# A convolutional MLP whose input is scaled by 1/rms once, with the three taps read from PSUM

## The chip, the core and the metric

The kernel runs on one core of a Trainium2 chip. Its engines are TensorE (matmuls; PE in the profile, PEld for the load of its stationary operand), VectorE (DVE), ScalarE (ACT), GpSimd (POOL) and SyncE (SP), which here only issues DMAs. The metric is device microseconds of one execution.

## The reference

Two transformer blocks and what lies between them are computed for 512 tokens of width 1024. The change touches the MLP of the first block:

```
h = _rmsnorm(x, ffn_norm_g[l])                    # x * g / rms(x), per token
u = einsum('bsd,df->bsf', h, w_up[l])             # 1024 -> 2 * 2816 features
u = _causal_dwconv(u, conv_w[l], conv_b[l])       # b + w0*u[s-2] + w1*u[s-1] + w2*u[s]
gate, val = split(u, 2, axis=-1)
x = x + einsum('bsf,fd->bsd', silu(gate) * val, w_down[l])
```

1/rms is one number per token. It may be multiplied in ahead of `w_up` or behind it, and must be in before the taps mix tokens.

## The kernel before

Every product is made of three matmuls: each float32 operand is held as a high half (rounded to the matmul's type) and a low half (what is left), and high x high, low x high and high x low are added in one PSUM bank. ScalarE makes the high halves, VectorE the low ones. Lines 751 to 753 are these three matmuls. Weights arrive in chunks of 1 MB in two slots; the high half of a chunk (`split_high`, L2340) and its low half (`split_low`, L1441) are each made in two pieces, and `split_high` waits until TensorE has left the slot (`ENDS[c - 2]`, L2339).

Activations lie with the features on the partitions: a tile of output is 128 features x 512 tokens, one bank. `by_feature` makes the two tiles of an up chunk, 24 matmuls each. There are four tile banks, used in turn; `next_bank` waits until the tile four before has been taken (`tile_taken`). The 22 gate and 22 value blocks of 128 features are worked in 11 pairs (the code's `granule` or `pair`) of two gate tiles, then two value tiles. After pairs 2, 4, 6, 8 and 10 comes a down product. Its first chunk is worked with k outermost over four banks:

```
for k in range(4):
    pe.wait_ge(g_ready, g_n.n + k + 1)
    for n in range(4):
        if k == 0:
            pe.wait_ge(tile_taken, first + n - 3)
```

The order on each engine is the order of the code, engine by engine; semaphores tie them together. In before, h is x times the gain only, in halves `h_hi`, `h_lo`. For each up tile VectorE takes the bank times `rstd` into `conv_u` (`take_up`, L1808), ScalarE makes `conv_y = w2 * conv_u + b` (`up`, L2585, an Identity), VectorE adds the taps w1 (L1819) and w0 (L1823), ScalarE applies Silu (L2591), VectorE multiplies gate and value (L1831), and the two halves `g_hi` (L2355), `g_lo` (L1455) go to the down product. The bank is free as soon as L1808 has read it.

Of the kernel before, what the change touches and what calls it, by code (L numbers as in the profile page):

```python
# [10 lines left out]
ALU = mybir.AluOpType  # L11
ACT = mybir.ActivationFunctionType
# [3 lines left out]
S = 512  # L16
D = 1024
KT = D // P
# [120 lines left out]
def build(nc, w, out):  # L139
# [5 lines left out]
    with ExitStack() as ctx:  # L145
# [3 lines left out]
        def sem(name):  # L149
            return ctx.enter_context(nc.semaphore(name))  # L150
# [13 lines left out]
        rstd = sb("rstd", [P, 2, S])  # L164
# [30 lines left out]
        f_z, f_a = at(12800, S), at(13312, S)  # L195
        mix_rs = row_stats[:, 0:4]
        conv_u, conv_y, conv_s = at(4096, 4, S + 2), at(6656, 4, S), at(8704, 2, S)
        gm_v, gm_u = at(0, TT, GATE), at(8192, 16, S)
        bs_all, ws_t, ws_sum, ws_stage = at(16384, 8, P), at(17408, 8, P), at(18432, 8, P), at(8192, 8, P)
        lat_q, lat_kv, lat_sq, rope_q = at(0, 3, S), at(6656, 2, S), at(4096, 5, S), at(4608, 2, S)  # L200
# [26 lines left out]
        tile_bank, s_bank, pt_bank, o_bank = bank[0:4], bank[4:6], bank[6], bank[7]  # L227
# [73 lines left out]
        y_std = sem("y_std")  # L301
        y_inv = sem("y_inv")
        y_gained = sem("y_gained")
        rope_copied = sem("rope_copied")
        rope_used = sem("rope_used")
        out_vector = sem("out_vector")
# [12 lines left out]
        def gain(name, i=0):  # L319
            c = COLUMN[name] + i  # L320
            return vec[:, c:c + 1]
# [403 lines left out]
        def _(pe):  # L725
            chunk, tile, h_n, g_n, stats = Count(), Count(), Count(), Count(), Count()
# [12 lines left out]
            def full(last):  # L739
                last.then_inc(tile_full, 1)  # L740
                tile.n += 1
# [22 lines left out]
                slot = slot_of(chunk.n)  # L764
                return [(view(w_hi, slot)[:, k, cut], view(w_lo, slot)[:, k, cut]) for k in range(n)]

            def by_feature(tiles=2, moving=None, arrive=None, first=0, pair=False, between=None):

                wait_chunk()
                for j in range(first, tiles):  # L770
                    dst = next_bank()[:]
                    parts = (range(0, 5), range(5, KT)) if j == 1 and between else (range(KT),)
                    for part in parts:
                        last = split_sum(dst, w_tiles(KT, slice(P * j, P * j + P)), moving or h_tiles(),
                                         arrive if j == 0 else None, part)
                        if part[-1] < KT - 1:
                            between()
                    full(last)
                if tiles == 2 or not pair:
                    chunk.n += 1  # L780

# [351 lines left out]
            first = tile.n  # L1133
# [36 lines left out]

            by_feature(arrive=h_n.n, between=lambda: stat(sq[:, 0, :]))
            h_n.n += KT
            by_feature()
            for n in range(5):
                for c in range(4):
                    by_feature()
                down()
            back(3, in_h=True)

# [20 lines left out]
            for half in range(2):  # L1200
                b = next_bank()
# [215 lines left out]
        def _(dve):  # L1417
# [4 lines left out]
            def keep_order(ins):  # L1422

                ins.then_inc(own, 1)
                mine.n += 1
# [6 lines left out]
            def split_low(pieces=PIECES):  # L1432

                for _ in range(pieces):
                    if low_n.n < PIECES * len(CHUNKS):
                        c, j = low_n.n // PIECES, low_n.n % PIECES
                        low_n.n += 1
                        if j == 0 or not SHARED[c]:
                            hi, lo, src = split_piece(c, j)
                            dve.wait_ge(w_hi_done, highs(c) + j + 1)  # L1440
                            V.tensor_tensor(lo, src, hi.bitcast(F32), ALU.subtract).then_inc(w_split, 1)  # L1441

            def take(fn):
# [358 lines left out]
            split_low()  # L1802
            finish_rstd(rstd[:, 0, :])

            def take_up():

                for j in range(4):
                    take(lambda b: V.tensor_tensor(conv_u[:, j, 2:], b[:], rstd[:, 0, :], ALU.mult))  # L1808
                    if j % 2:
                        split_low()  # L1810

            def gated(pair):

                def w_col(name, j):
                    return gain(name, 2 * pair + (j % 2) + 22 * (j // 2))
                for j in range(4):
                    acts.n += 1
                    dve.wait_ge(act_out, acts.n)
                    keep_order(V.scalar_tensor_tensor(conv_y[:, j, :], conv_u[:, j, 1:S + 1], w_col("conv_w1", j),  # L1819
                                                      conv_y[:, j, :], ALU.mult, ALU.add))  # L1820
                for j in range(4):
                    dve.wait_ge(own, mine.n - 3 + j)
                    V.scalar_tensor_tensor(conv_y[:, j, :], conv_u[:, j, 0:S], w_col("conv_w0", j),  # L1823
                                           conv_y[:, j, :], ALU.mult, ALU.add).then_inc(t_made, 1)
                    made.n += 1
                dve.wait_ge(t_made, made.n)
                lows_done()
                for j in range(2):
                    acts.n += 1
                    dve.wait_ge(act_out, acts.n)  # L1830
                    V.tensor_tensor(t_buf[:, j, :], conv_s[:, j, :], conv_y[:, 2 + j, :], ALU.mult).then_inc(t_made, 1)  # L1831
                    made.n += 1
# [9 lines left out]
            take_up()  # L1842
            gated(0)
            gated_low(0)
            for n in range(5):
                take_up()
                gated(2 * n + 1)
                gated_low(2 * n + 1)
                take_up()
# [464 lines left out]
        def _(act):  # L2314
# [31 lines left out]
            def taken(n=1):  # L2346

                tile.n += n
                act.wait_ge(tile_taken, tile.n)
# [226 lines left out]
            back(True, "ffn_norm_g")  # L2576
            root(rstd[:, 0, :], None, stat_bank[:], None, D)

            def up(granule):
                for j in range(4):  # L2580
                    if j % 2:
                        split_high()
                    taken()
                    c = 2 * granule + (j % 2) + 22 * (j // 2)
                    A(conv_y[:, j, :], conv_u[:, j, 2:], ACT.Identity, scale=gain("conv_w2", c),  # L2585
                      bias=gain("conv_b", c)).then_inc(act_out, 1)
                    acts.n += 1
                made.n += 4
                for j in range(2):
                    act.wait_ge(t_made, made.n - 3 + j)  # L2590
# [320 lines left out]
```

## Time and profile before

| | |
|---|---|
| time, median of 3 runs | 1955.98 us (1955.34 to 1956.61) |
| span of the profiled execution | 1955.1 us, 0.9 under that median |
| TensorE busy | 1937.1 us, 99% |
| VectorE busy | 1419.4 us, 73% |
| ScalarE busy | 854.3 us, 44% |
| GpSimd busy | 123.8 us, 6% |
| the convolutional MLP | about 449 to 804 us of the span |

Shares of busy time are means over many stages. For a change in one stage what counts is that stage's own stretch, and in it which engine waits for which.

### The profile page before, as it was taken

The numbers are of one execution on the slowest core, as the hardware profiler recorded it, in microseconds if no ns is written. First come the engines' busy times: TensorE is split into PE (matmuls) and PEld (weight loads), VectorE is DVE, ScalarE is ACT, GpSimd is POOL, SyncE is SP. The second block draws the span as 40 slices with busy tenths as digits, with TensorE's granted clock in tenths as the row PEclk, the third lists the DMA queues.
The fourth block names the chain that finished last, engine by engine and source line by source line (L and its number), as shares of the span: only waits on it lengthen the run. The fifth ranks groups of instructions, "written<-read, shape, count | busy, mean of one in ns | idle before, by whom it ended". The sixth has DMA issues, their size and how long they took to land.

```text
span 1955.1 us, 24513 instructions
## 1 busy us (share of the span) xinstructions
PE 1937.1 (99%) x9769; PEld 1623.6 (83%) x9769; DVE 1419.4 (73%) x1983; ACT 854.3 (44%) x1343; POOL 123.8 (6%) x152
## 2 busy tenths in 40 slices
PE   9999999999999999999999999999999999999998
PEld 8887777888888888888888899998877888888886
DVE  6665687568656665846477788888898778887787
ACT  5453464335333334533222444444357655444443
POOL 1001240000000000000000010000024310000000
PEclk9999999999999999999999999999999999999999
DMA  5322212212323232332322432332223132332311
GB/s 177 108 87 65 89 63 87 86 43 88 108 91 104 87 107 87 108 108 87 108 72 80 137 106 87 112 116 76 76 62 105 44 118 68 127 108 87 108 65 65
DMA packets 139826, 181.14 MB, mean 93 GB/s; under 512 B 9792, under 2 KB 98496, under 8 KB 139712
## 3 DMA queue, kind: packets, MB, share of 16 engines
q1 hardware_dynamic: 137824, 178.04, 28.3%
q8 instruction: 78, 1.28, 0.3%
q10 hardware_dynamic: 1632, 1.51, 0.2%
q14 instruction: 36, 0.29, 0.0%
q0 software_dynamic: 256, 0.02, 0.0%
HBM read 177.44 MB, written 2.10 MB: 92 GB/s over the span
## 4 chain that ended last, share of the span: by engine, by line
PE 94%; DVE 3%; ACT 1%; issue 1%; POOL 0%; ACTq 0%; DVEq 0%; POOLq 0%
PE bank L751 21%; PE bank L753 21%; PE bank L752 20%; PE bank L1293 5%; PE bank L1291 5%; PE bank L1292 5%; PE bank L915 4%; PE bank L794 2%; PE bank L796 2%; PE bank L795 2%; PE bank L907 2%; PE bank L1005 1%; PE bank L993 1%; PE bank L1220 1%; DVE w_lo L1441 1%
## 5 line engine op out<-in xcount | busy, mean ns | idle before, releaser
L751 PE MATMUL bank<-h_hi,w_hi 128*128 128x512 f32 x1384 | 546.0, 395 | 2.1 <-DVE w_lo L1441 1.2
L753 PE MATMUL bank<-h_hi,w_lo 128*128 128x512 f32 x1384 | 539.2, 390 | 0.0
L752 PE MATMUL bank<-h_lo,w_hi 128*128 128x512 f32 x1384 | 538.8, 389 | 0.0
L2340 ACT ACTIVATE w_hi<-raw 128x1024 fp32r<-128x1024 f32 (+2 forms) x207 | 203.2, 1020 | 260.6 <-PE bank L753 207.3
L751 PEld LDWEIGHTS bank<-h_hi,w_hi 128*128 128x128 f32 x1384 | 259.9, 188 | 58.6 <-issue 3.0
L752 PEld LDWEIGHTS bank<-h_lo,w_hi 128*128 128x128 f32 x1384 | 260.0, 188 | 54.5 <-issue 2.1
L753 PEld LDWEIGHTS bank<-h_hi,w_lo 128*128 128x128 f32 x1384 | 259.8, 188 | 54.5
L1441 DVE TENSOR_TENSOR w_lo<-raw,w_hi 128x1024 fp32r<-128x1024 f32 (+2 forms) x195 | 235.9, 1241 | 34.0 <-ACT w_hi L2340 33.3
L751 PE MATMUL bank<-g_hi,w_hi 128*128 128x512 f32 (+1 forms) x460 | 177.9, 387 | 1.7 <-issue 1.0
L753 PE MATMUL bank<-g_hi,w_lo 128*128 128x512 f32 (+1 forms) x460 | 172.6, 375 | 0.0
L752 PE MATMUL bank<-g_lo,w_hi 128*128 128x512 f32 (+1 forms) x460 | 172.3, 375 | 0.0
L2024 DVE TENSOR_TENSOR w_lo<-arena,w_hi 128x1024 fp32r<-128x1024 f32 x106 | 127.4, 1225 | 46.3 <-ACT w_hi L2682 46.2
L2682 ACT ACTIVATE w_hi<-arena 128x1024 fp32r<-128x1024 f32 x106 | 108.4, 1050 | 108.1 <-PE bank L753 99.0
L1503 DVE TENSOR_TENSOR resid<-bank,resid 128x512 f32<-128x512 f32 x168 | 112.0, 683 | 56.7 <-PE bank L753 55.4
L1293 PE MATMUL bank<-g_hi,w_lo 128*128 128x256 f32 x392 | 110.9, 283 | 0.0
L1292 PE MATMUL bank<-g_lo,w_hi 128*128 128x256 f32 x392 | 110.9, 283 | 0.0
L1291 PE MATMUL bank<-g_hi,w_hi 128*128 128x256 f32 x392 | 110.9, 283 | 0.0
L2682 ACT ACTIVATE w_hi<-raw 128x1024 fp32r<-128x1024 f32 x64 | 67.2, 1060 | 86.8 <-PE bank L1293 83.0
L751 PEld LDWEIGHTS bank<-g_hi,w_hi 128*128 128x128 f32 x460 | 86.6, 188 | 19.8 <-issue 4.5
L753 PEld LDWEIGHTS bank<-g_hi,w_lo 128*128 128x128 f32 x460 | 86.5, 188 | 15.9
L2420 ACT ACTIVATE arena<-bank 128x128 f32<-128x128 f32 (+3 forms) x104 | 44.6, 429 | 124.5 <-PE bank L907 124.1
L752 PEld LDWEIGHTS bank<-g_lo,w_hi 128*128 128x128 f32 x460 | 86.7, 189 | 14.3 <-issue 0.2
(304 smaller groups left out, 3216.8 us busy)
## 6 DMA issues: line engine op xcount, KB each, us to landing
raw<-w SPq DMA_DIRECT2D x32, 1024.0 KB, 5.4
arena<-w SPq DMA_DIRECT2D x32, 1024.0 KB, 5.1
raw<-w_up SPq DMA_DIRECT2D x22, 1024.0 KB, 5.2
raw<-a_w_in SPq DMA_DIRECT2D x16, 1024.0 KB, 5.3
raw<-w_in SPq DMA_DIRECT2D x11, 1024.0 KB, 5.3
raw<-w_down SPq DMA_DIRECT2D x11, 1024.0 KB, 5.0
raw<-w_mkv SPq DMA_DIRECT2D x8, 1024.0 KB, 5.2
raw<-a_w_out SPq DMA_DIRECT2D x8, 1024.0 KB, 5.1
```

What stands on the lines that cost most here:

```text
L751: nc.tensor.matmul(dst, a_hi, b_hi, start=(k == 0), stop=False)
L752: nc.tensor.matmul(dst, a_hi, b_lo, start=False, stop=False)
L753: last = nc.tensor.matmul(dst, a_lo, b_hi, start=False, stop=(k == n - 1))
L915: ins = nc.tensor.matmul(dst, a, b, start=first, stop=last)
L1291: nc.tensor.matmul(region, s_hi, m_hi, start=begin, stop=False, skip_group_check=kept)
L1292: nc.tensor.matmul(region, s_hi, m_lo, start=False, stop=False, skip_group_check=kept)
L1293: last = nc.tensor.matmul(region, s_lo, m_hi, start=False, stop=ends, skip_group_check=kept)
L1441: V.tensor_tensor(lo, src, hi.bitcast(F32), ALU.subtract).then_inc(w_split, 1)
L1503: take(lambda b: V.tensor_tensor(x[:, n, :], b[:], x[:, n, :], ALU.add))
L2024: V.tensor_tensor(b.ring(w_lo, kind, n, j), b.source(kind, n, j), b.ring(w_hi, kind, n, j).bitcast(F32), ALU.subtract).then_inc(w_split, 1)
L2340: A(hi, src, ACT.Copy).then_inc(w_hi_done, 1)
L2682: A(b.ring(w_hi, kind, n, j), b.source(kind, n, j), ACT.Copy).then_inc(w_hi_done, 1)
```

## The change

Pair 0 works as before, but while it runs VectorE makes `h_scaled = x * gain * rstd` (eight tiles), and once TensorE has passed the k-th part of h in tile 3, the last of pair 0, ScalarE rewrites `h_hi[k]` and VectorE `h_lo[k]` from it. From pair 1 on the banks hold finished u. ScalarE's Identity reads the bank, then VectorE's two taps read it, shifted by one and two tokens; the second gives it back. `take_up` is gone, and `conv_u` is used by pair 0 only.

```
@@ by_feature(..., passing=False): the second up chunk is passed k by k
+                        if passing and j == 1:
+                            if part[-1] == KT - 1:
+                                tile.n += 1
+                                last.then_inc(tile_full, 1)
+                            else:
+                                last.then_inc(h_passed, 1)
...
@@ TensorE's program
-            by_feature()
+            by_feature(passing=True)
             for n in range(5):
                 for c in range(4):
-                    by_feature()
+                    by_feature(arrive=h_n.n if n == 0 and c == 0 else None)
...
@@ VectorE
+            def take_first_up():
+                def first_up(j):
                     take(lambda b: V.tensor_tensor(conv_u[:, j, 2:], b[:], rstd[:, 0, :], ALU.mult))
+                first_up(0)
+                scale_normed(range(0, 4))
+                first_up(1)
+                split_low()
+                scale_normed(range(4, KT))
+                first_up(2)
+                for n in range(KT):
+                    low_half(h_lo[:, n, :], h_hi[:, n, :], h_scaled[:, n, :], None, h_ready)
+                first_up(3)
+                split_low()
...
+            def up_taps(pair):
+                for j in range(4):
+                    acts.n += 1
+                    dve.wait_ge(act_out, acts.n)
+                    bank_of_up = tile_bank[tile.n % 4]
+                    V.scalar_tensor_tensor(conv_y[:, j, 1:S], bank_of_up[:, 0:S - 1], w_col("conv_w1", pair, j),
+                                           conv_y[:, j, 1:S], ALU.mult, ALU.add).then_inc(tap_made, 1)
+                    taps.n += 1
+                    if j % 2:
+                        split_low()
+                    dve.wait_ge(tap_made, taps.n)
+                    take(lambda b: V.scalar_tensor_tensor(conv_y[:, j, 2:S], b[:, 0:S - 2], w_col("conv_w0", pair, j),
+                                                          conv_y[:, j, 2:S], ALU.mult, ALU.add))
...
@@ ScalarE
+            def high_of_scaled():
+                for n in range(KT):
+                    act.wait_ge(tap_made, n + 1)
+                    if n < KT - 1:
+                        act.wait_ge(h_passed, n + 1)
+                    else:
+                        act.wait_ge(tile_full, tile.n + 4)
+                    high_half(h_hi[:, n, :], h_scaled[:, n, :])
...
+                if granule == 0:
+                    split_high()
+                    high_of_scaled()
                 for j in range(4):
-                    if j % 2:
+                    if j % 2 and granule:
                         split_high()
...
+                        act.wait_ge(tile_full, tile.n + 1)
+                        src = tile_bank[tile.n % 4][:]
+                        tile.n += 1
```

VectorE in pair 0, from the reciprocal of the rms to the first taps, before (`bank,rstd` is a take, `w_lo` a piece of a weight split):

```order
L1493 RECIPROCAL rstd<-rstd 128x512 [waits std_done]
L1808 TENSOR_TENSOR arena<-bank,rstd 128x512 [waits tile_full,own]
L1808 TENSOR_TENSOR arena<-bank,rstd 128x512 [waits tile_full]
L1441 TENSOR_TENSOR w_lo<-raw,w_hi 128x1024 [waits w_hi_done] x2
L1808 TENSOR_TENSOR arena<-bank,rstd 128x512 [waits tile_full] x2
L1441 TENSOR_TENSOR w_lo<-raw,w_hi 128x1024 [waits w_hi_done] x2
L1819 SCALAR_TENSOR_TENSOR arena<-arena,vec 128x512 [waits act_out] x4
```

and the same place in the changed kernel (`resid,vec,rstd` is the scaling into `h_scaled`):

```order
L1507 RECIPROCAL rstd<-rstd 128x512 [waits std_done]
L1827 TENSOR_TENSOR arena<-bank,rstd 128x512 [waits tile_full,own]
L1842 SCALAR_TENSOR_TENSOR arena<-resid,vec,rstd 128x512 x4
L1827 TENSOR_TENSOR arena<-bank,rstd 128x512 [waits tile_full]
L1455 TENSOR_TENSOR w_lo<-raw,w_hi 128x1024 [waits w_hi_done] x2
L1842 SCALAR_TENSOR_TENSOR arena<-resid,vec,rstd 128x512 x4
L1827 TENSOR_TENSOR arena<-bank,rstd 128x512 [waits tile_full]
L1469 TENSOR_TENSOR h_lo<-arena,h_hi 128x512 [waits hi_done] x8
L1827 TENSOR_TENSOR arena<-bank,rstd 128x512 [waits tile_full]
L1455 TENSOR_TENSOR w_lo<-raw,w_hi 128x1024 [waits w_hi_done] x2
L1851 SCALAR_TENSOR_TENSOR arena<-arena,vec 128x512 [waits act_out] x4
```

The weight split behind the first two takes stands three steps later, and scalings and low halves stand ahead of the last take of the pair.

VectorE in pair 2, from its first tile to the down product's first takes (L1503), before:

```order
L1808 TENSOR_TENSOR arena<-bank,rstd 128x512 [waits tile_full] x2
L1441 TENSOR_TENSOR w_lo<-raw,w_hi 128x1024 [waits w_hi_done] x2
L1808 TENSOR_TENSOR arena<-bank,rstd 128x512 [waits tile_full] x2
L1441 TENSOR_TENSOR w_lo<-raw,w_hi 128x1024 [waits w_hi_done] x2
L1819 SCALAR_TENSOR_TENSOR arena<-arena,vec 128x512 [waits act_out] x4
L1823 SCALAR_TENSOR_TENSOR arena<-arena,vec 128x512 [waits own] x4
L1831 TENSOR_TENSOR arena<-arena 128x512 [waits act_out,g_ready,t_made]
L1831 TENSOR_TENSOR arena<-arena 128x512 [waits act_out]
L1503 TENSOR_TENSOR resid<-bank,resid 128x512 [waits tile_full] x4
```

and in the changed kernel, from the pair's second tile on:

```order
L1865 SCALAR_TENSOR_TENSOR arena<-bank,vec,arena 128x511 [waits act_out]
L1455 TENSOR_TENSOR w_lo<-raw,w_hi 128x1024 [waits w_hi_done] x2
L1871 SCALAR_TENSOR_TENSOR arena<-bank,vec,arena 128x510 [waits tile_full,tap_made]
L1865 SCALAR_TENSOR_TENSOR arena<-bank,vec,arena 128x511 [waits act_out]
L1871 SCALAR_TENSOR_TENSOR arena<-bank,vec,arena 128x510 [waits tile_full,tap_made]
L1865 SCALAR_TENSOR_TENSOR arena<-bank,vec,arena 128x511 [waits act_out]
L1455 TENSOR_TENSOR w_lo<-raw,w_hi 128x1024 [waits w_hi_done] x2
L1871 SCALAR_TENSOR_TENSOR arena<-bank,vec,arena 128x510 [waits tile_full,tap_made]
L1884 TENSOR_TENSOR arena<-arena 128x512 [waits act_out,g_ready,tile_taken]
L1884 TENSOR_TENSOR arena<-arena 128x512 [waits act_out]
L1517 TENSOR_TENSOR resid<-bank,resid 128x512 [waits tile_full] x4
```

A bank was given back by the take, the first thing done with a tile; now it is given back by the second tap (L1871), and in the second and fourth tile of a pair a weight split stands between the two taps.

ScalarE at the end of pair 2, before:

```order
L2585 ACTIVATE arena<-arena,vec 128x512 [waits tile_taken] x2
L2340 ACTIVATE w_hi<-raw 128x1024 [waits tile_full,w_loaded0]
L2340 ACTIVATE w_hi<-raw 128x1024
L2585 ACTIVATE arena<-arena,vec 128x512 [waits tile_taken]
L2591 ACTIVATE arena<-arena 128x512 [waits t_made] x2
L2340 ACTIVATE w_hi<-raw 128x1024 [waits tile_full,w_loaded1]
L2340 ACTIVATE w_hi<-raw 128x1024
L2355 ACTIVATE g_hi<-arena 128x512 [waits t_made,tile_full]
```

and in the changed kernel:

```order
L2658 ACTIVATE arena<-bank,vec 128x512 [waits tile_full] x2
L2394 ACTIVATE w_hi<-raw 128x1024 [waits tile_full,w_loaded0]
L2394 ACTIVATE w_hi<-raw 128x1024
L2658 ACTIVATE arena<-bank,vec 128x512 [waits tile_full]
L2670 ACTIVATE arena<-arena 128x512 [waits tile_taken] x2
L2394 ACTIVATE w_hi<-raw 128x1024 [waits tile_full,w_loaded1]
L2394 ACTIVATE w_hi<-raw 128x1024
L2409 ACTIVATE g_hi<-arena 128x512 [waits t_made,tile_full]
```

The order is the same; the Identity (`<-arena,vec` before, `<-bank,vec` now) waits for the full tile itself, and the weight split ahead of the last one stays there.

## Rows read from the trace of the kernel before

**Rows 1.** busy time and shares, and the granted clock in 40 slices

```profile
PE 1937.1 (99%) x9769; PEld 1623.6 (83%) x9769; DVE 1419.4 (73%) x1983; ACT 854.3 (44%) x1343; POOL 123.8 (6%) x152
...
PEclk9999999999999999999999999999999999999999
```

**Rows 2.** busy time by engine, clock, DMA share of 449 to 804 us

```profile
448.86:804.00 355.14, 354.90 (x1559) 292.10 (x1558) 229.66 (x296) 132.18 (x164) 0.00 (x0) 1.00 0.30 98
```

**Rows 3.** who waited for whom, 440 to 815: us in total, times, longest

```profile
DVE arena L1808 <- PE bank L753: 81.3, 23, 4.8
...
ACT w_hi L2340 <- PE bank L753: 78.3, 20, 9.2
```

**Rows 4.** timeline of TensorE: start us, us, engine, line, operation

```profile
460.65 0.39 PE L751 MATMUL bank<-h_hi,w_hi 128*128 128x512 f32 x1
...
466.09 0.39 PE L751 MATMUL bank<-h_hi,w_hi 128*128 128x512 f32 x1
...
471.53 0.39 PE L751 MATMUL bank<-h_hi,w_hi 128*128 128x512 f32 x1
```

**Rows 5.** groups by form: busy us, mean ns of one, idle before

```profile
L2585 ACT ACTIVATE arena<-arena,vec 128x512 f32<-128x512 f32 x44 | 35.6, 808 | 48.5 <-DVE arena L1808 48.5
...
L1819 DVE SCALAR_TENSOR_TENSOR arena<-arena,vec 128x512 f32<-128x512 f32 x44 | 30.1, 745 | 0.0
...
L1935 DVE SCALAR_TENSOR_TENSOR arena<-bank,vec,biases 128x512 f32<-128x512 f32 x16 | 11.7, 749 | 1.9 <-PE bank L1220 0.8
...
L2420 ACT ACTIVATE arena<-bank 128x512 f32<-128x512 f32 x22 | 13.2, 599 | 26.4 <-PE bank L907 26.4
...
L2355 ACT ACTIVATE h_hi<-arena 128x512 fp32r<-128x512 f32 x14 | 8.5, 638 | 10.1 <-DVE arena L1941 8.7 <-DVE arena L1831 1.4
```

**Rows 6.** timeline of VectorE behind 1/rms (x2: two in a row)

```profile
459.48 3.35 DVE L1493 RECIPROCAL rstd<-rstd 128x512 f32<-128x512 f32 x1 [0.66 <-ACT rstd L2369]
462.87 1.29 DVE L1808 TENSOR_TENSOR arena<-bank,rstd 128x512 f32<-128x512 f32 x2
465.39 2.36 DVE L1441 TENSOR_TENSOR w_lo<-raw,w_hi 128x1024 fp32r<-128x1024 f32 x2 [1.24 <-ACT w_hi L2340]
```

**Rows 7.** timeline of ScalarE, same place

```profile
463.60 0.81 ACT L2585 ACTIVATE arena<-arena,vec 128x512 f32<-128x512 f32 x1 [4.15 <-DVE arena L1808]
464.32 1.99 ACT L2340 ACTIVATE w_hi<-raw 128x1024 fp32r<-128x1024 f32 x2
```

**Rows 8.** timeline of TensorE at the first down product

```profile
515.05 0.39 PE L751 MATMUL bank<-g_hi,w_hi 128*128 128x512 f32 x1
...
517.09 0.39 PE L751 MATMUL bank<-g_hi,w_hi 128*128 128x512 f32 x1
```

**Rows 9.** timeline of VectorE there

```profile
515.25 0.69 DVE L1808 TENSOR_TENSOR arena<-bank,rstd 128x512 f32<-128x512 f32 x1 [4.75 <-PE bank L753]
516.40 2.36 DVE L1441 TENSOR_TENSOR w_lo<-raw,w_hi 128x1024 fp32r<-128x1024 f32 x2 [0.46 <-ACT w_hi L2340]
```

**Rows 10.** timeline of ScalarE there

```profile
515.31 2.01 ACT L2340 ACTIVATE w_hi<-raw 128x1024 fp32r<-128x1024 f32 x2 [3.96 <-PE bank L753]
517.22 0.80 ACT L2585 ACTIVATE arena<-arena,vec 128x512 f32<-128x512 f32 x1
```

**Rows 11.** timeline of TensorE where its clock fell

```profile
230.77 0.31 PE L907 MATMUL bank<-ident,arena 128*128 128x128 f32 x1 [0.59 <-DVE arena L1552]
233.18 0.79 PE L984 MATMUL bank<-w_hi,g_hi 128*128 128x512 f32 x1 [2.10 <-DVE w_lo L1441]
```

**Rows 12.** half-microseconds where it fell and rose (PEclk: third column from the end)

```profile
232.00:232.50 0.50, 0.00 (x0) 0.00 (x0) 0.50 (x1) 0.50 (x4) 0.43 (x2) 0.77 0.00 0
...
239.00:239.50 0.50, 0.50 (x5) 0.39 (x4) 0.47 (x2) 0.26 (x1) 0.41 (x1) 0.90 0.00 0
```

**Rows 13.** half-microseconds at the program's end

```profile
1947.50:1948.00 0.50, 0.17 (x1) 0.00 (x0) 0.40 (x1) 0.49 (x2) 0.00 (x0) 1.00 0.96 369
...
1952.50:1953.00 0.50, 0.00 (x0) 0.00 (x0) 0.00 (x0) 0.00 (x0) 0.00 (x0) 0.59 0.33 127
```

More of the change, by code:

```diff
@@ L197, in build @@
         conv_u, conv_y, conv_s = at(4096, 4, S + 2), at(6656, 4, S), at(8704, 2, S)
+        h_scaled = at(9728, KT, S)
         gm_v, gm_u = at(0, TT, GATE), at(8192, 16, S)
@@ L303, in build @@
         y_gained = sem("y_gained")
+        h_passed = sem("h_passed")
+        tap_made = sem("tap_made")
         rope_copied = sem("rope_copied")
@@ L765, in w_tiles, with by_feature @@
                 return [(view(w_hi, slot)[:, k, cut], view(w_lo, slot)[:, k, cut]) for k in range(n)]
-            def by_feature(tiles=2, moving=None, arrive=None, first=0, pair=False, between=None):
+            def by_feature(tiles=2, moving=None, arrive=None, first=0, pair=False, between=None, passing=False):
                 wait_chunk()
@@ L772, in by_feature @@
                     parts = (range(0, 5), range(5, KT)) if j == 1 and between else (range(KT),)
+                    if passing and j == 1:
+                        parts = [range(k, k + 1) for k in range(KT)]
                     for part in parts:
@@ L775, in by_feature @@
                                          arrive if j == 0 else None, part)
-                        if part[-1] < KT - 1:
+                        if passing and j == 1:
+                            if part[-1] == KT - 1:
[3 more added lines that the diff above has]
+                                last.then_inc(h_passed, 1)
+                        elif part[-1] < KT - 1:
                             between()
-                    full(last)
+                    if not (passing and j == 1):
+                        full(last)
                 if tiles == 2 or not pair:
@@ L1172, in _ @@
             h_n.n += KT
-            by_feature()
+            by_feature(passing=True)
             for n in range(5):
                 for c in range(4):
-                    by_feature()
+                    by_feature(arrive=h_n.n if n == 0 and c == 0 else None)
+                    if n == 0 and c == 0:
+                        h_n.n += KT
                 down()
@@ L1803, in _, with w_col, scale_normed, first_taps @@
             finish_rstd(rstd[:, 0, :])
-            def take_up():
-                for j in range(4):
-                    take(lambda b: V.tensor_tensor(conv_u[:, j, 2:], b[:], rstd[:, 0, :], ALU.mult))
-                    if j % 2:
[L1810 to L1815, printed above, removed]
+            taps = Count()
+            def w_col(name, pair, j):
+                return gain(name, 2 * pair + (j % 2) + 22 * (j // 2))
+            def take_first_up():
+                def first_up(j):
+                    take(lambda b: V.tensor_tensor(conv_u[:, j, 2:], b[:], rstd[:, 0, :], ALU.mult))
+                first_up(0)
[8 more added lines that the diff above has]
+                split_low()
+            def scale_normed(tiles):
+                for n in tiles:
+                    V.scalar_tensor_tensor(h_scaled[:, n, :], x[:, n, :], gain("ffn_norm_g", n), rstd[:, 0, :],
+                                           ALU.mult, ALU.mult).then_inc(tap_made, 1)
+                    taps.n += 1
+            def first_taps():
                 for j in range(4):
@@ L1818, in gated @@
                     dve.wait_ge(act_out, acts.n)
-                    keep_order(V.scalar_tensor_tensor(conv_y[:, j, :], conv_u[:, j, 1:S + 1], w_col("conv_w1", j),
+                    keep_order(V.scalar_tensor_tensor(conv_y[:, j, :], conv_u[:, j, 1:S + 1], w_col("conv_w1", 0, j),
                                                       conv_y[:, j, :], ALU.mult, ALU.add))
@@ L1822, in gated @@
                     dve.wait_ge(own, mine.n - 3 + j)
-                    V.scalar_tensor_tensor(conv_y[:, j, :], conv_u[:, j, 0:S], w_col("conv_w0", j),
+                    V.scalar_tensor_tensor(conv_y[:, j, :], conv_u[:, j, 0:S], w_col("conv_w0", 0, j),
                                            conv_y[:, j, :], ALU.mult, ALU.add).then_inc(t_made, 1)
                     made.n += 1
-                dve.wait_ge(t_made, made.n)
+            def up_taps(pair):
[5 more added lines that the diff above has]
+                                           conv_y[:, j, 1:S], ALU.mult, ALU.add).then_inc(tap_made, 1)
+                    taps.n += 1
+                    if j % 2:
[3 more added lines that the diff above has]
+                                                          conv_y[:, j, 2:S], ALU.mult, ALU.add))
+            def gated(pair):
+                if pair:
+                    dve.wait_ge(tile_taken, tile.n)
+                else:
+                    dve.wait_ge(t_made, made.n)
                 lows_done()
@@ L1840, in gated_low @@
                         low_half(h_lo[:, 6 + j, :], h_hi[:, 6 + j, :], t_buf[:, j, :], None, h_ready)
-            take_up()
+            take_first_up()
+            first_taps()
             gated(0)
@@ L1845, in _ @@
             for n in range(5):
-                take_up()
+                up_taps(2 * n + 1)
                 gated(2 * n + 1)
                 gated_low(2 * n + 1)
-                take_up()
+                up_taps(2 * n + 2)
                 gated(2 * n + 2)
@@ L2577, in _ @@
             root(rstd[:, 0, :], None, stat_bank[:], None, D)
+            def high_of_scaled():
[3 more added lines that the diff above has]
+                        act.wait_ge(h_passed, n + 1)
+                    else:
+                        act.wait_ge(tile_full, tile.n + 4)
+                    high_half(h_hi[:, n, :], h_scaled[:, n, :])
             def up(granule):
+                first = tile.n
+                if granule == 0:
+                    split_high()
+                    high_of_scaled()
                 for j in range(4):
-                    if j % 2:
+                    if j % 2 and granule:
                         split_high()
-                    taken()
                     c = 2 * granule + (j % 2) + 22 * (j // 2)
-                    A(conv_y[:, j, :], conv_u[:, j, 2:], ACT.Identity, scale=gain("conv_w2", c),
+                    if granule == 0:
+                        taken()
+                        src = conv_u[:, j, 2:]
+                    else:
+                        act.wait_ge(tile_full, tile.n + 1)
+                        src = tile_bank[tile.n % 4][:]
+                        tile.n += 1
+                    A(conv_y[:, j, :], src, ACT.Identity, scale=gain("conv_w2", c),
                       bias=gain("conv_b", c)).then_inc(act_out, 1)
                     acts.n += 1
-                made.n += 4
+                    if granule == 0 and j == 0:
+                        split_high()
+                if granule == 0:
+                    made.n += 4
                 for j in range(2):
-                    act.wait_ge(t_made, made.n - 3 + j)
+                    if granule:
+                        act.wait_ge(tile_taken, first + 1 + j)
+                    else:
+                        act.wait_ge(t_made, made.n - 3 + j)
                     A(conv_s[:, j, :], conv_y[:, j, :], ACT.Silu).then_inc(act_out, 1)
```

## The prediction, made before the changed kernel had run

> **What bounds the kernel now.** The first view to read is the page's busy shares: TensorE 1937.1 us of a span of 1955.1, 99%, at a granted clock of nine tenths or more in every slice [rows 1]. A change of other engines' work can therefore win only what TensorE waits, and lose whatever it newly waits. So the second view is the stretch that the change touches, from TensorE's first up matmul to the end of the last down product: 355.14 us, TensorE busy 354.90, VectorE 229.66, ScalarE 132.18, clock 1.00 [rows 2]. The most that can be won here is 0.24 us. The third view, who waited for whom, says the same from the other side: VectorE's take (L1808) waited 81.3 us for TensorE's tiles and ScalarE's weight halves 78.3 us [rows 3]. Both are servants with time to spare; the question is only where TensorE meets one of them with little slack.
>
> TensorE's pace gives the scale. The first matmuls of tiles 2, 3 and 4 start at 460.65, 466.09 and 471.53: 5.44 us for 24 matmuls, 0.227 us each [rows 4]. (Tiles are numbered from the first up tile; pair n has tiles 4n to 4n+3.) A set of three for one k takes 0.68 us. Times of the sum are those of the profiled execution, whose span of 1955.1 us lies 0.9 us under the median of 1955.98 of the runs; I add what I find to the median.
>
> **The change, part by part.**
> TensorE: the same matmuls. Two kinds of wait are different: tile 4 now waits for each rewritten k of h, and every bank is given back later.
>
> VectorE: forty takes of 0.69 us (rows' line L1808) go, 27.5 us of busy time; the 80 taps of pairs 1 to 10 read the bank. Added once: eight scalings and eight low halves. ScalarE: eight high halves added once, and its Identity of pairs 1 to 10 reads the bank. By form, a scalar_tensor_tensor takes 745 ns from SBUF (L1819) and 749 ns where its first input is a bank (L1935), so I charge a tap 0.75 us [rows 5]. An Identity with two column operands took 808 ns from SBUF (L2585), a plain copy from a bank 599 (L2420) [rows 5]; nothing here shows an Identity from a bank, so it lies between 0.60 and 0.81, and I take 0.75, nearer to the row with the same operands. None of the busy time counts by itself: TensorE's work covers it, by the 0.24 us above. Operations of VectorE in a row start about 0.09 us before the one before has ended (two takes in 1.29 us for 0.69 each [rows 6]), so a step is 0.60 for a take or a low half, 0.66 for a tap or a scaling, 2.28 for the two pieces of a weight split.
>
> On the price of a bank as source there is a rule of the Trainium skill, in VectorE: DVE Perf Modes, section on the TRN2 errata: its table has a fixed part of 120 cycles from PSUM against 58 from SBUF, some 65 ns more at 0.96 GHz for each instruction. Here 749 against 745 ns does not bear that out for this operation [rows 5]. By the page the path below would be two taps, 0.13 us, longer at each down product, 0.65 us in all; by the rows nothing.
>
> *Place 1, behind the first pair.* Tile 4 starts at 471.53 if nothing holds it [rows 4]. It now needs h's rewritten first k. VectorE has 1/rms when the reciprocal ends, and goes on at 462.87 [rows 6]. From there it issues a take (0.60), four scalings (2.64), a take (0.60), a weight split (2.28), four scalings (2.64), a take (0.60): 9.36 us, so the first low half starts at 472.23 and is done at 472.92. ScalarE's side isn't late: its weight split no longer stands behind an Identity (it started at 464.32 in before, behind the one at 463.60 [rows 7]) and can start as soon as tile 1 has ended at 460.65, and its eight high halves of 0.638 us [rows 5] keep step with tile 3's sets of 0.68. With 0.1 us from semaphore to matmul TensorE starts tile 4 at 473.0, 1.5 us late. After that a low half every 0.60 us stays ahead of 0.68 us a set. Bounds: 1.2 if scalings issue as takes do, 1.9 if each costs its full length. The next weights are the tightest follow-up: VectorE ends the low halves at 477.1, takes tile 3 (477.7), splits weights (480.0), does the eight taps of pair 0 (485.3) and its products (486.6); ScalarE's high halves of them follow to 487.4. Only then does it serve pair 1: an Identity (488.1), a weight split (490.0), an Identity (490.7). VectorE's tap and split behind it end at 493.8, and TensorE wants that chunk for tile 8 at 473.0 + 4 x 5.44 = 494.8. It holds with about 1 us.
>
> *Place 2, five times, ahead of each down product.* An up tile needs the bank of the tile four before it, so a bank has three tiles, 16.3 us, to come free; a release 2 to 7 us behind the tile's end is hidden there. The down product is different: it writes its first k to four banks in turn, three matmuls each. Its first matmul starts at 515.05 and the one that writes the fourth bank at 517.09 [rows 8]. So the last up tile's bank must be free 2.04 us after that tile's end. In before it was: the take started at 515.25 and ended 0.69 later [rows 9], 1.15 us before it was needed. Now its release is the end of a chain: ScalarE's weight split comes ahead of the Identity and can't start before the tile's end, because the slot that it writes is the one TensorE has just left. It starts at 515.31 and the Identity behind it at 517.22 [rows 10]; these two are in the same order in both kernels. Then 0.75 of Identity, to 517.97, VectorE from 518.02, the first tap (0.66), a weight split that now stands between the taps (2.28), the second tap (0.75, to 521.71), 0.1 to the matmul: 521.8. TensorE stands from 517.09 to 521.8, 4.7 us. Bounds 4.5 (Identity 0.60) and 4.8 (0.81). Waiting behind that matmul is all of TensorE's queue; the down product's second weights are late by nothing, since TensorE is late too. Five down products: 23.5 us.
>
> *The clock.* Such a stop can cost more than its length. In before, among short matmuls with gaps, TensorE stood 2.10 us and resumed at 233.18 [rows 11]; the granted clock fell from 1.00 (2.4 GHz) to 0.50 (1.2 GHz) at 232.3, and was back at 239.05: half of the half-microsecond with 0.77, and a fifth of the one with 0.90 [rows 12]. TensorE ran 5.9 us of that at half speed, which lost 2.9 us. Against it: at the end of the program TensorE's last matmul ends at about 1947.7, and the clock falls only in the half-microsecond from 1952.50 [rows 13], 4.8 us later. So 4.7 us of nothing can leave the clock alone or not. The bounds are 0 and 2.9 us a stop; I take 1.6, just over the middle, since one of two such places lost the clock although it stood for less: 8.0 us for five. The 1.5 us at place 1 between dense matmuls I charge nothing.
>
> The Trainium skill (TensorE: Matmul & The Clock Gate, section on HAM oscillation) says that idle gaps between bursts of matmuls send the clock back to half rate each time. By that rule all five stops cost, 1989 at the price taken from the rows; the fall at 232.3 agrees with it, the 4.8 us at the end of the program do not, which is why rival B has a third of the chance.
>
> Sum: 1.5 + 23.5 + 8.0 = 33.0; 1956.0 + 33.0 = 1989.
>
> **The rivals.**
> *A, the forecast*: the five stops and the clock falling behind most of them: 1984 to 1997.
> *B, the stops alone*: the clock holds through all or nearly all. For it the end of the program, against it the fall at 232.3. 1956.0 + 1.5 + 23.5 = 1981, from 1979 with the lower bounds.
> *C, not slower*: the last up bank is free within the 2.04 us, so that the lighter VectorE is all that is left. It would need the Identity ahead of the weight split and no split between the taps (0.2 + 0.75 + 0.05 + 0.66 + 0.75 = 2.4 us: even then 0.4 late), or fewer matmuls in the queue that need the fourth bank early. It decides from a release 2.04 us behind the tile; the order of both engines speaks against it. Then only place 1 is left or gone: 1955.7 to 1957.5.
> *D, the weights too*: VectorE's splits come so late that TensorE also waits for w_lo at chunk starts. At pair 1 the slack is 1 us; in later pairs the split ends about 6 us behind the pair's second tile (0.2 + 1.9 + 0.75 + 0.7 + 2.4) and is wanted 10.9 behind it, which speaks against it. If it happened at each of the ten later pairs by 1 us: 1999.
>
> **How the numbers follow.** A 0.54, B 0.32, C 0.06, D 0.08. The predicted time is A's, 1989. The range runs from B's low end, 1979, to A's clock bound 1956 + 1.7 + 24 + 14.5 = 1996, widened to 1998 for part of D; it leaves out C and most of D. About 0.2%, 4 us, is what a measurement here can tell from no change. Faster 0.02, same 0.04 (both from C), slower 0.94.
>
> **What would show it.** In the profile after: TensorE's waits, now 0.24 us in this stretch, show five waits of about 4.7 us ended by VectorE's second tap, each 2.04 us behind the last up tile, and one of about 1.5 us ended by h_lo. VectorE's row before each is tap, w_lo twice, tap. The granted clock of the slices behind them shows A or B. The Identity's and taps' forms give the two prices. It is wrong if TensorE's waits there are under 3 us, if they stand at other places (w_lo at a chunk's start), or if the time is under 1975.

## The result, and the profile after

The changed kernel takes 1990.26 us (1988.65 to 1991.22, 4 runs) against 1956.2 us for the kernel before in the runs beside it: a ratio of 1.0174, 95% interval 1.0162 to 1.0186. It is slower by 34 us; 1989 was forecast.

The page's busy shares and clock after, where [rows 1] stood:

```profile
PE 1947.8 (98%) x9769; PEld 1630.8 (82%) x9769; DVE 1408.1 (71%) x1959; ACT 856.0 (43%) x1351; POOL 124.1 (6%) x152
...
PEclk9999999999999999999999999999999999999999
```

TensorE has the same 9769 matmuls and is counted as busier by 10.7 us, in a span that is 34.2 us longer. VectorE does less (1408.1 for 1419.4), as intended. The clock's row of tenths shows nothing. The MLP's stretch by engine does, beside [rows 2]:

```profile
448.86:837.40 388.54, 364.68 (x1557) 298.60 (x1556) 216.94 (x271) 133.29 (x171) 0.00 (x0) 0.97 0.27 89
```

33.4 us longer, TensorE idle for 23.9 us, and a mean clock of 0.97 where it was 1.00. (This window ends two matmuls earlier in the work than that of [rows 2]; matmul by matmul the stretch is 33.9 us longer, as the table below shows.) Who waited for whom, TensorE alone, 440 to 850 us (total, times, longest); in before this stretch had no such row:

```profile
PE bank L754 <- DVE arena L1871: 22.5, 5, 4.5
PE bank L754 <- DVE h_lo L1469: 1.4, 1, 1.4
```

L1871 is the second tap, L1469 the low half of h. The five stops look alike. TensorE's timeline at the first:

```profile
516.90 0.39 PE L754 MATMUL bank<-g_hi,w_hi 128*128 128x512 f32 x1
...
518.71 0.39 PE L756 MATMUL bank<-g_hi,w_lo 128*128 128x512 f32 x1
523.59 0.79 PE L754 MATMUL bank<-g_hi,w_hi 128*128 128x512 f32 x1 [4.50 <-DVE arena L1871]
524.18 0.63 PE L755 MATMUL bank<-g_lo,w_hi 128*128 128x512 f32 x1
```

Nine matmuls of the down product, three banks, then the tenth would start at 518.94 (518.71 + 0.227) and starts at 523.59: 4.65 us. The chain behind it, on ScalarE and then VectorE (beside [rows 10] and [rows 9]):

```profile
517.15 2.01 ACT L2394 ACTIVATE w_hi<-raw 128x1024 fp32r<-128x1024 f32 x2 [4.72 <-PE bank L756]
519.07 0.76 ACT L2658 ACTIVATE arena<-bank,vec 128x512 f32<-128x512 f32 x1
```

```profile
519.86 0.75 DVE L1865 SCALAR_TENSOR_TENSOR arena<-bank,vec,arena 128x511 f32<-128x511 f32 x1 [5.76 <-ACT arena L2658]
520.53 2.35 DVE L1455 TENSOR_TENSOR w_lo<-raw,w_hi 128x1024 fp32r<-128x1024 f32 x2
522.79 0.74 DVE L1871 SCALAR_TENSOR_TENSOR arena<-bank,vec,arena 128x510 f32<-128x510 f32 x1
```

VectorE itself sat idle for 5.76 us ahead of the first tap. It isn't overloaded; the order of waits is long. When TensorE resumed, its matmuls started 0.43 us apart and not 0.227. The same stretch by engine (the third column from the end is the granted clock):

```profile
508.00:518.70 10.70, 10.70 (x48) 8.84 (x48) 5.09 (x6) 3.27 (x5) 0.00 (x0) 1.00 0.31 98
518.90:523.60 4.70, 0.20 (x2) 0.01 (x1) 3.71 (x5) 1.97 (x4) 0.00 (x0) 0.90 0.00 0
523.60:529.50 5.90, 5.90 (x14) 4.64 (x15) 1.27 (x2) 0.00 (x0) 0.00 (x0) 0.50 0.54 181
529.50:533.00 3.50, 3.50 (x17) 2.88 (x16) 0.00 (x0) 0.00 (x0) 0.00 (x0) 1.00 0.00 0
```

14 matmuls in 5.9 us at 1.2 GHz, 17 in 3.5 us at 2.4. The third row is the part of the loss that the busy share hides: TensorE counts as fully busy in it. Here the clock fell while TensorE still stood (0.90 in the second row). At the last three stops it was still 1.00 when TensorE resumed and fell about 0.8 us later; the matmuls then ran at half clock for 3.4 us each time, and for 4.8 us behind the second stop.

Since both kernels issue the same matmuls, the starts of the same matmul can be subtracted. TensorE's first matmul of each down product and of the up product that follows it, read from both timelines:

| landmark | before | after | later by | step |
|---|---|---|---|---|
| resumes behind the sum of squares (pair 0) | 458.16 | 458.34 | 0.18 | |
| down 1 starts | 515.05 | 516.90 | 1.85 | 1.67 |
| down 1 has ended | 537.11 | 546.21 | 9.10 | 7.25 |
| down 2 has ended | 602.69 | 618.48 | 15.79 | 6.69 |
| down 3 has ended | 668.28 | 690.17 | 21.89 | 6.10 |
| down 4 has ended | 733.90 | 761.89 | 27.99 | 6.10 |
| down 5 has ended | 799.48 | 833.57 | 34.09 | 6.10 |

No other step of the span reaches 0.15 us. The loss is one step of 1.67 us behind the first pair and five at the down products, these five 32.2 us together: 33.9 in all.

### The profile page after: what moved, and what is told of

Read it like the earlier page. It is cut to its first block, busy times and chain, and to the rows that moved or that the text cites. A ratio compares the mean times of both kernels' runs of the same rounds, so it can differ in the third digit from the quotient of the medians.

```text
span 1989.3 us, 24545 instructions
## 1 busy us (share of the span) xinstructions
PE 1947.8 (98%) x9769; PEld 1630.8 (82%) x9769; DVE 1408.1 (71%) x1959; ACT 856.0 (43%) x1351; POOL 124.1 (6%) x152
## 4 chain that ended last, share of the span: by engine, by line
PE 92%; DVE 4%; ACT 2%; issue 1%; POOL 0%; ACTq 0%; DVEq 0%; POOLq 0%
PE bank L754 20%; PE bank L756 20%; PE bank L755 20%; PE bank L1306 5%; PE bank L1307 5%; PE bank L1305 5%; PE bank L927 3%; PE bank L806 2%; PE bank L808 2%; PE bank L807 2%; PE bank L919 1%; DVE w_lo L1455 1%; PE bank L1017 1%; PE bank L1005 1%; ACT w_hi L2394 1%
## 5 line engine op out<-in xcount | busy, mean ns | idle before, releaser
L754 PE MATMUL bank<-g_hi,w_hi 128*128 128x512 f32 (+1 forms) x460 | 182.5, 397 | 23.9 <-DVE arena L1871 22.5
L1865 DVE SCALAR_TENSOR_TENSOR arena<-bank,vec,arena 128x511 f32<-128x511 f32 x40 | 29.9, 747 | 100.4 <-ACT arena L2658 100.4
```

Of the source, the lines that this page charges most:

```text
L754: nc.tensor.matmul(dst, a_hi, b_hi, start=(k == 0), stop=False)
```

## The experiments

Ten kernels were run, each against the kernel before on the same chip. Their waits are TensorE's in the MLP's stretch; steps are as in the table above. In each line of results the ratio is to the kernel before, with its 95% interval.

### Is it the moment at which the last bank comes free?

*The down product bank by bank.* On TensorE only:

```
-                for k in range(4):
-                    for n in range(4):
+                for n in range(4):
+                    for k in range(4):      # the same 16 parts, bank n finished before bank n+1
```

> The changed kernel, with one thing turned on TensorE: the first chunk of each down product in the MLP is worked bank by bank (all four k for the first bank, then the next) instead of k by k over four banks. The fourth bank is then wanted 8.2 us after the last up tile and not 2.0. Theory (the last up bank is released late, 6.7 us behind its tile): all five stops and the clock losses behind them vanish, what is left is the 1.7 us behind the first pair: 1957.9 us. Rival (the taps that read the banks, or the extra semaphores, slow TensorE or its neighbours wherever they run): the order of the banks changes little, 1985 to 1990 us.

Measured 1955.73 us, 1.0001 (0.9991 to 1.001). The only wait left:

```profile
PE bank L754 <- DVE h_lo L1470: 1.4, 1, 1.4
```

All five stops and all falls of the clock behind them are gone, with every bank still read by Identity and taps. The rival, that bank reads or semaphores slow TensorE, is out. But the time is 2.2 us under my number, and 1.55 of it show in the trace: the five steps are not 0 but -0.30, -0.30, -0.31, -0.34, -0.30. More on them below.

*The scaling alone.* Pairs 1 to 10 as in the kernel before, but with h scaled:

```
+                    take(lambda b: V.tensor_copy(conv_u[:, j, 2:], b[:]))   # then Identity and taps from conv_u
```

> Only one part of the change: h is scaled by 1/rms once behind the first pair, but pairs 1 to 10 copy each bank to SBUF as the kernel before did and take Identity and taps from there. Theory: the scaling alone costs what TensorE waits for the first rewritten low half of h, 1.7 us once: 1957.9 us, no stop at a down product, clock at 1.00. Rival (the scaling is the expensive part, for instance because TensorE waits at every chunk for weights that VectorE splits later): over 1965 us.

Measured 1957.97 us, 1.001 (1.0 to 1.0019); one wait of 1.4 us ended by the low half of h, a step of 1.67, none at the down products. The scaling costs what was said; the rest belongs to the taps from the banks.

### Which operations make the stop, and when does the clock fall?

*VectorE's weight split behind the second tap.*

```
-                    if j % 2:
-                        split_low()
                     dve.wait_ge(tap_made, taps.n)
                     take(lambda b: V.scalar_tensor_tensor(conv_y[:, j, 2:S], ...))
+                    if j % 2:
+                        split_low()
```

> The changed kernel, with VectorE's weight split moved from between the two taps to behind the second. The release of the last up bank comes 2.2 us earlier, so each of the five stops is 2.5 us instead of 4.65. Theory A (a stop costs its length, and the clock falls only behind long ones): 1956.2 + 1.7 + 5 x 2.5 = 1970.4 us, granted clock 1.00. Theory B (any stop lets the clock fall, 1.8 us each as in the changed kernel): 1979.4 us, five stretches at half clock.

Measured 1971.75 us, 1.008 (1.0065 to 1.0095). Five waits of 2.35 us, or 2.51 counted from start to start as the 4.65 above. Steps of 2.38, 2.39, 2.36, 3.80, 2.38: the fourth is the one behind which the clock fell (0.50 from about 722.7 to 726.1 us). Theory A is nearly right, but a stop of this length doesn't always leave the clock alone.

*ScalarE's Identity ahead of its weight split*, VectorE's left between the taps:

```
-                    if j % 2 and granule:
-                        split_high()
                     A(conv_y[:, j, :], src, ACT.Identity, ...)
+                    if granule and j % 2:
+                        split_high()
```

> The changed kernel with only ScalarE's order changed: in the second and fourth tile of a pair the Identity comes ahead of the weight split; VectorE's split stays between the taps and now waits for ScalarE's. The last bank comes free 5.0 us behind its tile: five stops of 3.0 us, less 0.3 each for the earlier take: 1956.2 + 1.7 + 13.5 = 1971.4 us if the clock holds. With stops of 2.4 us it fell behind one of five, with 4.65 behind all; if it falls behind two or three of these, 1 to 3 us each: about 1975. If it falls behind none, 1971.4.

Measured 1976.23 us, 1.0103 (1.0083 to 1.0122), from runs of 1972.3, 1973.5, 1978.9 and 1981.6. The waits are 2.83 us each, 3.0 from start to start:

```profile
PE bank L754 <- DVE arena L1871: 14.2, 5, 2.8
```

In the profiled run (1978.9) the clock fell at all five, and the steps are 4.25 to 4.44 where the stops alone would give 2.7. The run of 1972.3 is within 1 us of the stops alone, and its mean granted clock is 0.998, as in the kernel before; the runs of 1978.9 and 1981.6 have 0.994 and 0.992. So with waits of 2.83 us the same program loses the clock at all five stops in one execution and at few or none in another. Which, in the runs without a trace, isn't known.

*Both.*

> The changed kernel, with both weight splits out of the release's way: ScalarE's Identity ahead of its weight split in the second and fourth tile of a pair, and VectorE's weight split behind the second tap. The release is then Identity 0.77, tap, tap: the last bank comes free 2.6 us behind its tile, wanted 2.04 behind. Theory: five stops of 0.55 us, no fall of the clock: 1956.2 + 1.7 + 2.8 = 1960.7 us. If any stop let the clock fall: 1969.7 us. If bank reads themselves cost TensorE: over 1980 us.

Measured 1959.91 us, 1.0017 (1.0008 to 1.0026). TensorE at the first down product:

```profile
516.99 0.39 PE L756 MATMUL bank<-g_hi,w_lo 128*128 128x512 f32 x1
517.78 0.50 PE L754 MATMUL bank<-g_hi,w_hi 128*128 128x512 f32 x1 [0.40 <-DVE arena L1869]
```

517.78 - 516.99 - 0.23 = 0.56 us, as worked out from the durations; the clock held. The steps are 0.35 to 0.42. Together these two orders account for all but 0.56 us of the stop: 4.65 from start to start, 3.0 or 2.5 with one of them turned, 0.56 with both. What is left are the Identity and the two taps. TensorE also restarts slowly: its next matmul starts at 518.12, 0.34 us later and not 0.227, though the clock is full. Every stop here costs this 0.1 us on top.

*A longer stop.* Three operations on scratch of 0.6 us each ahead of the second tap of the last tile of each even pair:

```
+                    if j == 3 and pair % 2 == 0:
+                        for d in range(3):
+                            V.tensor_tensor(h_scaled[:, 4 + d, :], h_scaled[:, d, :], rstd[:, 0, :], ALU.mult)
```

> The changed kernel with three more VectorE operations (0.6 us each, on scratch) ahead of the second tap of the last tile of every pair that a down product follows. Theory (the release of that bank sets the stop, one for one): each stop grows by 1.8 to 6.45 us, +9 us, and the clock falls behind all five as before, costing 1.4 to 3 us each: 1999 us (1997 to 2004). Rival (the stop is set by something else that ends at the same time, the weights or g): 1990 us.

Measured 1999.42 us, 1.022 (1.0204 to 1.0235):

```profile
PE bank L754 <- DVE arena L1874: 31.5, 5, 6.3
```

31.5 for 22.5: 1.8 us a stop, one for one, and the clock fell at all five.

*The same delay where another up pair follows* (`if j % 2 and pair % 2`), the control:

> The changed kernel with three more VectorE operations (0.6 us each, on scratch) between the taps of the second and fourth tile of every odd pair, that is of the pairs that another up pair follows. Theory (only the release ahead of a down product counts; elsewhere a bank has 16.3 us): banks come free 1.8 us later there, twenty operations and more of VectorE are added, and the time stays that of the changed kernel, 1990 us, with five stops of 4.65 us and no other. Rival (late banks or a busier VectorE cost everywhere): +1.8 us at each of five pairs, 1999 us, as in the run with the longer stops.

Measured 1989.42 us, 1.0173 (1.016 to 1.0187), the changed kernel's time. VectorE did 30 more operations of 0.69 us and gave ten banks back 1.8 us later each; TensorE's waits are

```profile
PE bank L754 <- DVE arena L1874: 22.5, 5, 4.5
PE bank L754 <- DVE h_lo L1469: 1.4, 1, 1.4
```

as without. A late release costs at the down product and nowhere else.

### The 0.3 us at each down product that nobody had counted

*Both places mended*: bank by bank, and behind the first pair (loops shortened):

```
                 first_up(0)
                 scale_normed(range(0, 4))
-                first_up(1)
                 split_low()
-                scale_normed(range(4, KT))
-                first_up(2)
-                for n in range(KT): low_half(...)
-                first_up(3)
+                for n in range(4): low_half(n), then scaling 4 + n
+                for n in range(4, KT): low_half(n)
+                first_up(1), first_up(2), first_up(3)
```

> The changed kernel with both of its places mended: the first chunk of each down product bank by bank, and behind the first pair VectorE makes the low halves of h ahead of the takes of tiles 1 to 3 and between the scalings, so that the first is ready by 469.5 us, when TensorE wants it at 471.5. Theory: no wait at either place, and the 0.3 us per down product that VectorE's late take of the first down tile cost in the kernel before is gone too: 1956.2 - 1.5 = 1954.7 us. Rival (the 0.3 us in the bank-by-bank run was noise of another stage): 1956.2 us or more.

Measured 1955.21 us, 0.9994 (0.9985 to 1.0002). Five steps of -0.3 again, and the wait for the low half is gone. The step behind the first pair is still 0.50 us, for 1.67: TensorE now stands 0.26 us at tile 8, for the weights that the prediction had as the tightest (VectorE's split of them ends at 493.24):

```profile
492.81 0.39 PE L756 MATMUL bank<-h_hi,w_lo 128*128 128x512 f32 x1
493.30 0.50 PE L754 MATMUL bank<-h_hi,w_hi 128*128 128x512 f32 x1
```

*Bank by bank on the kernel before*, the same edit as in the first experiment:

> The kernel before, with only the first chunk of each down product worked bank by bank. Theory: the 0.3 us per down product comes from the moment at which VectorE takes the first down tile, behind the taps and products of the pair; with the tile full 8 us earlier the wait ahead of the second chunk is gone: 1954.7 us, five steps of -0.3 against the kernel before. Rival (the 0.3 us came with the taps in the banks): 1956.2 us, no steps.

Measured 1955.22 us, 0.9996 (0.9988 to 1.0005), and no steps: my theory of the moment at which the tile is full fell. The stand, of TensorE ahead of the second chunk of the down product, is still there, a start-to-start of 0.44 for 0.23:

```profile
525.47 0.39 PE L753 MATMUL bank<-g_hi,w_lo 128*128 128x512 f32 x1
525.91 0.47 PE L751 MATMUL bank<-g_hi,w_hi 128*128 128x512 f32 x1
```

VectorE there takes the first down tile at 525.08, behind its taps and products, although the tile had been full since about 517.7. The kernel before shows the same pair (525.70, then 526.14), with the take at 525.31. So does the run with the scaling alone (526.90, then 527.34), whose VectorE does the same eight taps: the scaling isn't what removes it.

*The first down tile taken ahead of the gate products*, on the kernel before:

```
                 lows_done()
+                if pair and pair % 2 == 0:
+                    back_tile(0)                 # the down product's takes then start at tile 1
                 for j in range(2):
                     ... V.tensor_tensor(t_buf[:, j, :], conv_s[:, j, :], conv_y[:, 2 + j, :], ALU.mult)
```

> The kernel before, with VectorE taking the first tile of each down product ahead of the pair's gate products instead of behind them (about 524.2 instead of 525.3). Theory (the 0.3 us that TensorE stands ahead of the second down chunk is VectorE's place in its own order, not the moment at which the tile is full; this is what the bank-by-bank run on the kernel before could not change): five steps of -0.3, the stand at 525.9 gone, 1954.6 us. Rival (the stand is the wait for the chunk's weights): 1956.1 us, no steps.

Measured 1954.89 us beside 1955.41 of the kernel before, 0.9994 (0.9985 to 1.0003). VectorE's timeline (this execution runs 2.35 us ahead of that of before here, so its 521.84 stands beside 524.19):

```profile
521.84 0.69 DVE L1503 TENSOR_TENSOR resid<-bank,resid 128x512 f32<-128x512 f32 x1
522.45 1.28 DVE L1833 TENSOR_TENSOR arena<-arena 128x512 f32<-128x512 f32 x2
```

The stand is gone and the five steps are -0.30, -0.30, -0.31, -0.34, -0.30, with no tap read from a bank. Each is about 0.2 us of standing and 0.1 of slow restart. So the 1.5 us are VectorE's place in its own order: in the kernel before the eight taps and two products stand ahead of the take. The changed kernel wins them too, because its VectorE has not eight taps but two to do behind the last tile. They are inside its five steps: its trace has no stand ahead of the second chunk.

Against the kernel before, this version gains 1.55 us in the traces of this stretch, and the one with both places mended 1.05. By the runs each is 0.06% faster than the kernel before, and the version that gained no step 0.04%; no interval excludes no change, so the times alone don't show the gain.

## Why the prediction was right, and where not

- **TensorE is the bound and only its waits count.** Right, and the control shows it: 30 more VectorE operations cost nothing. But the figure set on it, that 0.24 us were all that could be won, is a step that failed. It was read from TensorE's busy time [rows 2]. A matmul's row lasts 0.39 us and the next starts 0.227 later [rows 4], so a stand of 0.2 us lies under the row before and doesn't show as idle. The starts show it. At least 1.5 us could be won, and the change won them.
- **Behind the first pair, 1.5 us.** 1.67, within the bounds of 1.2 to 1.9. VectorE came to the first low half 9.37 us behind its start (463.05 to 472.42) for 9.36 worked out; TensorE started 0.15 us behind the end of that low half; the 0.1 in the sum had no row behind it. Its next matmuls lost another 0.1.
- **Five stops of 4.7 us.** 4.65 at the first, all five waits within 0.01 us of each other. The Identity from a bank took 768 ns for the 0.75 that was taken between 0.60 and 0.81, the taps 747 and 746 for 0.75. The estimate of some 65 ns more for a PSUM source, from the table of the Trainium skill (VectorE: DVE Perf Modes, the TRN2 errata), isn't borne out by these either: 747 and 746 beside 745 from SBUF [rows 5].
- **The clock, 1.6 us a stop, 8.0 in all.** It fell at all five, but the size was too small. With the 0.3 us a down product that was won, a step is 4.35 without the clock; the steps leave 2.90, 2.34 and three times 1.75, 10.5 in all. Half of the time at half clock, 5.9, 4.8 and three times 3.4 us, gives nearly the same. About 0.1 of each is the slow restart, so the clock itself cost some 10 us for the 8.0. The ends of the range for one stop, 0 and 2.9, hold each of them. The choice between them, the middle, was a guess between two places of before: that place and the end of the program [rows 11 to 13] could not say which stops lose the clock. The experiments say only part of it: in the profiled runs it fell at none of five waits of 0.4 us, at one of five of 2.35, and at all of 2.83, 4.5 and 6.3.
- **The sum.** 1.5 + 23.5 + 8.0 = 33.0 were forecast; 1.67 + 23.25 - 1.5 + 10.5 = 33.9 came. Two misses, the gain not seen and the clock under-priced, partly cancelled; the closeness of 1989 to 1990.3 is luck to that extent.
- **The rivals.** A held. B (stops without the clock, 1981) would have been nearly right for stops half as long: with waits of 2.35 us the clock held at four of five. C's deciding point, a release 2.04 us behind the tile, was right: with both splits moved the release comes 2.6 us behind it and TensorE stands 0.56. D did not happen, yet its tightest place, the weights of tile 8 with about 1 us in hand, is where TensorE stood next once the wait ahead of it was gone.

## What to carry to other kernels

A buffer's slack differs from place to place: here a bank has 16.3 us where another up pair follows, and the last bank has 2.04 at a down product, which touches all banks in turn. Before a release is moved to the end of a longer chain, look for the place where the buffer is wanted first, and count everything in that engine's order ahead of the release, above all work for others such as a weight split. Then either take that work out of the chain or let the consumer finish one buffer before it opens the next. And where matmuls overlap, read the start-to-start times of the same matmul in both traces; the busy share hid both a stand of 0.2 us and the 10 us that half clock cost.

## What the runs showed of the hardware

The granted clock fell from 2.4 to 1.2 GHz around stops of TensorE that stood between dense matmuls, sometimes during the stop and sometimes after TensorE had resumed (about 0.8 us after, at three stops of the changed kernel). In that kernel it then stayed there for 3.4, 4.8 or 5.9 us of dense matmuls before it rose. The same program with waits of 2.83 us ran in 1972.3 and in 1981.6 us. The Trainium skill (TensorE: Matmul & The Clock Gate, HAM oscillation) shows a kernel in which TensorE waits for a DMA between bursts of matmuls and loses the clock at each such wait; the five waits of 4.5 us, and those of 6.3, agree with that. The waits of 2.35 us, at which four of five kept the clock, are shorter than the waits of its example.

The kernel before has one such place of its own, near 232 us [rows 11, 12], and executions differ there. In both that follow TensorE waited the same 2.10 us, and only one of them lost the clock. The stretch 231 to 240 in the profiled run of before, and then in that of the kernel with the early take (same code there, span 1951.2 us):

```profile
231.00:240.00 9.00, 6.90 (x26) 4.97 (x26) 7.42 (x12) 4.09 (x11) 3.65 (x6) 0.62 0.36 117
```

```profile
231.00:240.00 9.00, 6.86 (x38) 5.16 (x39) 8.66 (x13) 5.68 (x16) 5.24 (x9) 1.00 0.33 117
```

With the clock at 1.00 this execution's lead over the other grew here from 0.5 us, just ahead of 233, to 2.35 us at 266: 1.8 us. That is more than the 1.5 us that the last experiments were about, so a gain of that size is seen in the steps and hardly in the times.
